# The 32x32 block transpose of VectorE takes over the turns of the delta rule's inverse

### Which function is being tuned?

```python
    low = jnp.where(tri_strict, jnp.einsum("bnhcd,bnhsd->bnhcs", k_beta, kc) * decay, 0.0)
    a_mat = low + jnp.eye(CHUNK, dtype=jnp.float32)
    ...
    sol = lax.linalg.triangular_solve(a_mat, rhs, left_side=True, lower=True, unit_diagonal=True)
    u, w = sol[..., :DV], sol[..., DV:]
    ...
    def step(state, inp):
        q_i, k_i, u_i, w_i, a_i, gl_i = inp
        v_new = u_i - jnp.einsum("bhck,bhkv->bhcv", w_i, state)
        o_i = (jnp.einsum("bhck,bhkv->bhcv", q_i, state)
               + jnp.einsum("bhcs,bhsv->bhcv", a_i, v_new))
        state = state * gl_i[..., None, None] + jnp.einsum("bhck,bhcv->bhkv", k_i, v_new)
        return state, o_i
```

### What does the change do?

The matrices are block diagonal with blocks of 32 or less until the level of 16 is done, so that a transpose of every 32x32 block by itself turns the whole. The first turn of a step (`XT_t` to `X_t`) and those behind levels 0 to 3 are now one VectorE transpose of 128x512 each. Behind level 4 (blocks of 64) only the two blocks off the diagonal are turned, by two transposes of 32 partitions x 4 heads x 32. TensorE's six `turn` calls of a step and ScalarE's six copies of their banks are gone, with their semaphores. VectorE waits for its own update of `X_t` before it transposes. `r_ready` is waited for at the last level instead of the first.

```diff
@@ -817,8 +817,6 @@
                     if n == 2:
                         pe.wait_ge(S["q_conv"], 2)
                     turn(G[1], tok_t).then_inc(S["q_turned"], 1)
-                pe.wait_ge(S["xt0_ready"], n + 1)
-                turn(G[0], XT_t).then_inc(S["x0_turned"], 1)
                 run(stream, more[1])
                 for l in range(NL):
                     if l == 0:
@@ -827,7 +825,6 @@
                         pe.wait_ge(S["x0_ready"], n + 1)
                     else:
                         pe.wait_ge(S["x_ready"], n * (NL - 1) + l)
-                        turn(G[3], X_t).then_inc(S["xt_turned"], 1)
                     if l < N_MASKED:
                         pe.wait_ge(S["upb_ready"], n * N_MASKED + l + 1)
                     elif l < NL - 1:
@@ -847,7 +844,7 @@
                         sum_squares(GRP + 1 + n)
                     if l:
                         pe.wait_ge(S["xt_ready"], n * (NL - 1) + l)
-                    else:
+                    if l == NL - 1:
                         pe.wait_ge(S["r_ready"], n + 1)
                     pe.wait_ge(S["ys_ready"], n * NL + l + 1)
                     b = LEVELS[l]
@@ -1284,15 +1281,10 @@
                     o = slice(h * P, (h + 1) * P)
                     last = A(R_t[:, o], G[4][:, o], ACT.Copy, scale=sc[:, 8 + h:9 + h])
                 last.then_inc(S["ks_evac"], 1)
-                act.wait_ge(S["x0_turned"], n + 1)
-                A(X_t, G[0][:, :], ACT.Copy).then_inc(S["x0_ready"], 1)
                 act.wait_ge(S["up_ready"], n + 1)
                 A(heads(up32[0:32, :])[:, :, 32:64], heads(Up_t[0:32, :])[:, :, 32:64], ACT.Copy)
                 A(heads(up32[64:96, :])[:, :, 96:128], heads(Up_t[64:96, :])[:, :, 96:128], ACT.Copy).then_inc(S["up32_ready"], 1)
                 for l in range(NL):
-                    if l:
-                        act.wait_ge(S["xt_turned"], n * (NL - 1) + l)
-                        A(XT_t, G[3][:, :], ACT.Copy).then_inc(S["xt_ready"], 1)
                     act.wait_ge(S["y_done"], n * NL + l + 1)
                     if l < NL - 1:
                         A(Ys_t, G[2][:, :], ACT.Copy).then_inc(S["ys_ready"], 1)
@@ -1889,7 +1881,8 @@
                     ins.then_inc(S["up_ready"], 1)
                 v.wait_ge(S["up_ready"], n + 1)
                 ch(TT(heads(XT_t), heads(Up_t), over_heads(cs(C_MU)), ALU.mult))
-                TT(heads(XT_t), over_heads(ident), heads(XT_t), ALU.subtract).then_inc(S["xt0_ready"], 1)
+                ch(TT(heads(XT_t), over_heads(ident), heads(XT_t), ALU.subtract))
+                nc.vector.transpose(X_t, XT_t).then_inc(S["x0_ready"], 1)
                 level_mask(0)
                 level_mask(1)
                 if last_c:
@@ -1912,12 +1905,18 @@
                         return bank[:, 0:256].rearrange("p (n b) -> p n b", b=b)
 
                     v.wait_ge(S["z_done"], n * NL + l + 1)
-                    if l:
-                        v.wait_ge(S["x_ready"], n * (NL - 1) + l)
-                    else:
+                    if l == 0:
                         v.wait_ge(S["x0_ready"], n + 1)
                     if l < NL - 1:
                         TT(half(X_t, 0), half(X_t, 0), packed(G[4]), ALU.subtract).then_inc(S["x_ready"], 1)
+                        v.wait_ge(S["x_ready"], n * (NL - 1) + l + 1)
+                        if b < 32:
+                            nc.vector.transpose(XT_t, X_t).then_inc(S["xt_ready"], 1)
+                        else:
+                            for q in (0, 64):
+                                turned = nc.vector.transpose(heads(XT_t[q:q + 32, :])[:, :, q + 32:q + 64],
+                                                             heads(X_t[q + 32:q + 64, :])[:, :, q:q + 32])
+                            turned.then_inc(S["xt_ready"], 1)
                     else:
                         TT(half(XT_t[0:64, :], 1), half(XT_t[0:64, :], 1), packed(G[3][0:64, :]), ALU.subtract)\
                             .then_inc(S["xt_final"], 1)
```

More of the change, by code:

```diff
@@ L358, in build @@
             step_in rows_read d_ready er_ready qdec_ready scores_done tok_done tok_evac ks_done ks_evac up_ready attn_ready
-            xt0_ready x0_turned x0_ready r_ready xt_turned xt_ready x_ready upb_ready up32_ready y_done ys_ready z_done xt_final xr_done vn_ready vnt_ready kv_done s_decayed state_ready
+            x0_ready r_ready xt_ready x_ready upb_ready up32_ready y_done ys_ready z_done xt_final xr_done vn_ready vnt_ready kv_done s_decayed state_ready
             o_done oss_ready ygdn_ready
```

### What does the profiler show before the change?

The page is one execution under the profiler, slowest core; times in us unless marked ns, Lnnn a source line. Parts: engine busy times, 40 slices in busy tenths (PEclk is TensorE's granted clock), DMA queues, the critical chain, the costliest instruction groups (busy, mean ns, idle before and its releaser), DMA issues.

```text
span 1308.3 us, 14554 instructions; the slowest of 8 cores (1292.0 to 1308.3 us)
## 1 busy us (share of the span) xinstructions
PE 1133.0 (87%) x5502; PEld 838.2 (64%) x5502; DVE 982.4 (75%) x1189; ACT 680.1 (52%) x945; POOL 22.1 (2%) x40
## 2 busy tenths in 40 slices
PE   4177769899999898999998787998999999998986
PEld 4166557687878776888786675755555656554443
DVE  2588859845676666576657667589899999989897
ACT  5122236656353547524233113376787877767666
POOL 2100000000000000000001000000000000000000
PEclk9677779888889999999999888998999999999999
DMA  9898962636464657466657888899999999999995
GB/s 271 243 303 259 297 183 95 170 107 191 139 169 144 207 168 210 160 193 208 215 171 235 283 303 288 277 321 323 324 335 335 337 332 333 339 326 342 331 343 175
DMA packets 149397, 326.55 MB, mean 250 GB/s; under 512 B 6114, under 2 KB 61714, under 8 KB 143118
## 3 DMA queue, kind: packets, MB, share of 16 engines
q1 hardware_dynamic: 147280, 320.00, 75.8%
q0 software_dynamic: 2016, 5.60, 2.5%
q10 hardware_dynamic: 32, 0.03, 0.0%
HBM read 325.05 MB, written 0.56 MB: 249 GB/s over the span
## 4 chain that ended last, share of the span: by engine, by line
PE 43%; DVE 24%; DMA 21%; ACT 5%; issue 4%; SPq 3%; DVEq 0%; ACTq 0%; POOLq 0%
DVE w_lo L1591 11%; DMA raw<-w_ada 7%; PE acc L613 5%; PE acc L615 5%; PE acc L617 4%; DMA raw_ffn<-w_up 4%; DVE ada_one L1631 4%; PE G L643 3%; SPq L535 3%; PE acc L1064 2%; DMA raw_ffn<-w_down 2%; PE nbG L861 2%; DMA raw<-w_in 2%; PE acc L1065 2%; PE acc L1066 2%
## 5 line engine op out<-in xcount | busy, mean ns | idle before, releaser
L1108 ACT ACTIVATE w_hi<-raw 128x1024 fp32r<-128x1024 f32 x154 | 158.9, 1054 | 176.0 <-DMA raw<-w_in 146.6
L1591 DVE TENSOR_TENSOR w_lo<-raw,w_hi 128x1024 fp32r<-128x1024 f32 x154 | 185.5, 1219 | 63.1 <-ACT w_hi L1108 62.3
L1591 DVE TENSOR_TENSOR w_lo<-raw_ffn,w_hi 128x1024 fp32r<-128x1024 f32 x174 | 207.6, 1221 | 21.8 <-ACT w_hi L1108 21.0
L1108 ACT ACTIVATE w_hi<-raw_ffn 128x1024 fp32r<-128x1024 f32 x174 | 179.7, 1056 | 62.2 <-DMA raw_ffn<-w_up 16.8
L613 PE MATMUL acc<-x_hi,w_hi 128*128 128x512 f32 x416 | 175.9, 423 | 10.7 <-DVE w_lo L1591 9.3
L615 PE MATMUL acc<-x_lo,w_hi 128*128 128x512 f32 x416 | 174.9, 420 | 0.0
L617 PE MATMUL acc<-x_hi,w_lo 128*128 128x512 f32 x416 | 172.6, 415 | 0.0
L1631 DVE SCALAR_TENSOR_TENSOR ada_one<-raw,cond,ada_one 128x1024 f32<-128x1024 f32 x102 | 130.7, 1282 | 22.2 <-DMA raw<-w_ada 19.1
L613 PEld LDWEIGHTS acc<-x_hi,w_hi 128*128 128x128 f32 x416 | 83.3, 200 | 28.6 <-issue 12.0
L1082 PE MATMUL G<-w_hi,hid 128*128 128x512 f32 x176 | 77.0, 437 | 18.6 <-DVE w_lo L1591 18.4
L615 PEld LDWEIGHTS acc<-x_lo,w_hi 128*128 128x128 f32 x416 | 83.7, 201 | 14.3 <-issue 0.5
(11 more groups left out here) (396 smaller groups left out, 2090.0 us busy)
## 6 DMA issues: line engine op xcount, KB each, us to landing
raw<-w_ada SPq DMA_DIRECT2D x63, 1024.0 KB, 7.0
raw_ffn<-w_up SPq DMA_DIRECT2D x53, 1024.0 KB, 22.0
raw<-w_in SPq DMA_DIRECT2D x44, 1024.0 KB, 7.8
raw_ffn<-w_down SPq DMA_DIRECT2D x25, 1024.0 KB, 26.7
raw<-w_up SPq DMA_DIRECT2D x19, 1024.0 KB, 22.2
kv<-w_ada SPq DMA_DIRECT2D x30, 512.0 KB, 10.5
raw<-w_ada SPq DMA_DIRECT2D x26, 512.0 KB, 12.9
kv<-w_in SPq DMA_DIRECT2D x12, 1024.0 KB, 9.1
```

Of the source, the lines that this page charges most:

```text
L1108: A(part_at(w_hi, part), src_of(part), ACT.Copy).then_inc(S["hi_ready"], 1)
L1591: TT(part_at(w_lo, part), src_of(part), part_at(w_hi, part).bitcast(F32), ALU.subtract)\
```

### How fast was the old version?

| | |
|---|---|
| time, median of 3 runs | 1301.66 us (1301.32 to 1303.66) |
| time of the profiled execution | 1310.13 us |
| its span, slowest core (6) | 1308.3 us |
| spans of the 8 cores | 1292.0 to 1308.3 us |
| mean granted clock of TensorE, dies 0 and 1 | 0.943, 0.933 |
| busy: TensorE, VectorE, ScalarE, GpSimd | 87%, 75%, 52%, 2% |
| delta rule's steps | about 285 to 690 us |
| copies of the turned X to `XT_t` (ScalarE, L1295) | 40, mean 593 ns |
| updates of `X_t` (VectorE, L1920) | 40, mean 422 ns, 77.7 us idle before them |

### What happened to the run time?

Faster: a run takes 0.66% less time than it did.

With the change the kernel took 1296.22 us (median of 6 runs), against 1302.01 us for the kernel before in the same comparison. The ratio is 0.9934, with a 95% interval of 0.9909 to 0.9960: 0.66% faster, or 8.6 us. It is formed from fast runs alone (one of the six with the change was slow, 1359.86 us) and is not the quotient of the two medians, which is 0.9956, or 5.8 us. In a second comparison on another chip the ratio was 0.9923 (0.9888 to 0.9958).

The account below looks back on a forecast made before the run. TensorE was taken to set the pace, with its turns on the chain. Gains of 4 x 1.0 us in the first group and 4 x 1.5 us in the second made 10 us: 1292 us, between 1283 and 1304.

Parts of the forecast that it names:

- TensorE sets the pace: In the inversion steps TensorE is busy for 51.31 of 53 us (first head group) and 48.70 of 50 us (second).
- 23.3 us in all: TensorE's six turns a step, on the chain that ended last: 24 x 0.53 + 24 x 0.44 us over both groups.
- four turns of six in the first group: Per step of the first group, 4 turns of 0.53 us on the path less 1.1, about 1.0 us gained.
- ScalarE's copies: ScalarE loses 48 copies of about 0.6 us, done beside TensorE's work, so they give little.
- The estimate of 0.68 us for the large one: One VectorE transpose of 128x512, estimated from the masked product of the same shape; five are added in a step.
- that of 0.4 for the pair: The two small VectorE transposes of a step together, estimated at about 0.4 us.
- the transposes of levels 0 to 2 fit: In levels 0 to 2 VectorE's new transposes fit, as it waits 2.83 us for TensorE before its update.
- about 1.1 us lengthens the step: VectorE's transposes behind levels 3 and 4, where it has a backlog and TensorE waits, lengthen each step by about 1.1 us.
- The fifth step: Like each step of the second group: 6 x 0.44 less 1.1, about 1.5 us shorter, as VectorE's backlog is shorter there.
- The way to the other side: A 128x512 transpose takes 1.36 us, backlog begins at level 2, each step about 1 us longer: 1310 us; slower had chance 0.16.

### Why the prediction came true, and where its steps missed

The forecast was 1292 us, 10 us faster, within 1283 to 1304. Measured was 1296.22 us, and 8.6 us faster by the ratio. (In what follows a step inverts one chunk's matrices in six levels, 0 to 5, and four steps make up a head group.)

**The main cause: TensorE's queue time.** The prediction said that TensorE sets the pace and that the turns, 0.53 and 0.44 us each and 23.3 us in all, stand on the chain. The runs bear this out as the main cause. With the six turns of a step put back as dead work, read by nobody, while VectorE's transposes stayed and ScalarE copied nothing, the ratio went from 0.9934 to 1.0049, 15 us, though on two chips. Within one chip the change with dead turns and no copies had 1.0049, the change with dead copies and no turns 0.9974: at least 9.8 us for the turns. The third step of the second group went from 39.8 to 42.2 us with the turns back. Six turns of 0.44 us are 2.6 us a step, and the undisturbed steps got 2.4 to 2.5 of it. But not all 23.3 us stand on the chain: 10 to 15 us were given. In the second step of the first group six turns more cost only 0.1 us, because behind level 3 TensorE waits for VectorE and, without the turns, loses its clock there as well (8.3 us instead of 7.1 for that stretch). The sum took four turns of six in the first group without a reason, and their 0.53 us came from a core at a clock of 0.81. On a core at full clock a turn took 0.44. The chain of a level in the second group now has nothing between the products and the projection (the chain that ended last, core 1 after the change):

```profile
654.65 0.84 PE nbG L858 x8
655.49 0.28 PE acc L617
655.77 0.23 PE acc L613
656.00 0.24 PE acc L615
656.24 0.23 PE acc L617
656.47 0.23 PE acc L613
656.70 0.89 PE G L643 x8
```

**ScalarE's copies.** The prediction gave them little. With six dead copies a step on ScalarE the ratio was 0.9974, against 0.9934 and 0.9923 for the change. That is 0.4 to 0.5% at overlapping intervals, on chips of different clock. The clean steps were about 0.5 us longer in the second group, but so they were on that chip in a kernel without the copies there, and the first two steps were no longer at all. Beside a full TensorE queue, on one chip, the copies made 0.07% (1.0049 without, 1.0056 with them). So "little" holds; the exact size stays open.

**The price of the transposes.** The estimate of 0.68 us for the large one was right (0.712), that of 0.4 for the pair low (0.61). The net price was sized about right: the kernel before with the transposes added as dead work took 0.56% more, 7.3 us, where the prediction's terms make 8 x 1.1 = 8.8 us. Its place was wrong. The prediction said that the transposes of levels 0 to 2 fit. In the second step of the first group the one behind level 2 doesn't: from that update to the next takes 7.0 us instead of 6.3 on the undisturbed cores, because VectorE is already behind (it normalises q there).

The step of the prediction that failed is "about 1.1 us lengthens the step", for the transposes behind levels 3 and 4. It priced them at their own length, in all 8 steps alike, and had no term for the clock. In the second step of the first group they cost 2.7 to 2.8 us: 58.5 us with both on VectorE, 55.7 with both turned by TensorE again. Half of that is their own work: a core that kept its full clock in a repetition of the change took 57.1 us, 1.4 more than 55.7. The other 1.3 us is the clock: from level 3's update to level 4's that core took 6.98 us, the others 8.3, with the same wait. Over the first group the two late places made 8.0 us (207.0 to 199.0 us), 2.0 a step in the mean and 0.4 to 2.8 by step, although TensorE had 8 turns more to do without them. (The two numbers are from two chips; on the chip of the second the change with dead copies on ScalarE had 207.8.) In the second group's steps 6 and 7 the transposes cost next to nothing: added as dead work they left the median of step 7 at 42.1 us and took that of step 6 from 42.1 to 42.4.

**The fifth step.** It was to become 1.5 us shorter, like the others of its group, and became 1.4 us longer (51.2 to 52.6). The prediction has no row for it and no term for the weights' transfers. From level 3's update to level 4's its median went from 6.6 to 8.5 us. Core 0 before:

```profile
531.68 1.06 ACT L1108 ACTIVATE w_hi<-raw 128x1024 fp32r<-128x1024 f32 x1
...
538.57 1.08 PE L861 MATMUL nbG<-work 128*128 128x64 f32 x8 [1.71 <-ACT work L1298]
```

Core 1 after:

```profile
531.42 1.06 ACT L1105 ACTIVATE w_hi<-raw 128x1024 fp32r<-128x1024 f32 x1 [1.54 <-DMA raw<-w_in]
...
537.82 1.94 PE L858 MATMUL nbG<-work 128*128 128x64 f32 x8 [3.34 <-ACT work L1290]
```

ScalarE stands still for a weight that has not landed, the copy that TensorE needs is behind it in ScalarE's queue, and TensorE waits 3.34 us instead of 1.71 and goes on at half clock. Before, seven cores had no such wait for the weight and one had 0.22 us. With the change all 8 had one, of 0.2 to 4.1 us. With the late turns of the first group on TensorE, where this step is reached sooner still, it was 2.0 to 3.6 us on all 8. So part of what is saved ahead of this place is waited away in it. That the transfer itself is the limit there is the likely reading; no run moved it.

**Luck.** The terms made up for each other. The first group gave about 2 us on the cores that ran at full clock before (208.8 to 207.0) where 4 were forecast, the second 7.2 (180.7 to 173.5) where 6 were, and 3.9 of these came in step 8 alone. That the sum came so near is luck in part.

**Why a late 0.71 us costs more than 0.71 us.** The transpose stands in front of the low half of a weight that TensorE waits for. With the change TensorE waited 2.49 us there instead of 0.59, and soon behind the wait its 512-column products started 0.43 us apart instead of 0.23 for some 3.5 us: from 2.4 to 1.2 GHz, by the ratio of the starts. The second step's mean granted clock was 0.94 to 0.97 on all cores in the change's first run, and 1.00 on all with the late turns back on TensorE, whose wait was 1.78 us. The Trainium skill, page "TensorE: Matmul & The Clock Gate", section "HAM oscillation — how this bites in real kernels", tells of a kernel in which each wait for data between bursts of products drops the clock, and the next burst starts cold. The trace agrees in the drop (0.63 us a product, 0.40 ahead of the wait of 2.49 us), but here the first two products behind the wait still ran at full speed, and on two cores of a repetition the same wait cost no clock at that place.

**The way to the other side.** Its condition, a transpose of 1.36 us, was not met: it takes 0.712.

**A part that wasn't forecast.** Step 8 went from 45.0 to 41.1 us, more than its six turns. Before, TensorE's chain on core 0 had products 0.43 us apart behind sixteen one-column products there, and a turn of 0.85 us:

```profile
652.08 1.68 PE nbG L661 x16
653.76 0.98 PE nbG L861 x8
654.74 0.53 PE acc L615
655.27 0.43 PE acc L617
...
656.98 0.85 PE G L594 x4
```

After the change they follow at 0.23 us on core 1. Two cores of before had a whole clock in this step and took 43.9 and 44.0 us, the other six 45.3 to 45.4 at 0.96, so that on those six 1.4 us is the clock. In the second comparison's trace five of the cores had a step 8 of 42.6 us or more at a granted clock of 0.90 to 0.96, the others 41.0 to 41.4, so that this part, about 1.5 us, comes and goes and isn't owed to the change with certainty.

### What carries over to other kernels?

Where one engine sets the pace, work that leaves its queue is worth its own time there, even if nobody waited for it, up to the place where another engine or a transfer is the later one (0.1 us for six turns in the second step). Work moved to another engine is free where that engine idles and dear where its result is already late. So choose the engine by the place in the step and not by the kind of work: here the early transposes belong on VectorE and the last two of each step of the first group on TensorE, and that split had the lowest ratio of this study (0.9894, 0.9853 to 0.9934; it touches the change's interval, on another chip). Before an instruction is put ahead of something that TensorE waits for, add the clock to its price: look in the timeline whether the products behind the wait are longer. And read the plan from a core at full clock: the core whose rows the prediction used had a clock of 0.81 in the first group, and VectorE idle for 18 us of a window of 53; on the six others it was idle for 12 to 16 us of the same window.

### What did the runs show of the hardware?

- The same wait doesn't always cost the clock. With the change a wait of 2.49 us in the second step was followed by half clock on 14 of 16 cores of two runs, and not on the other two. With turns and transposes both in the queue a wait of 2.03 to 2.05 us was followed by it on one core of 16. With only the level 3 turn back on TensorE, cores 0 and 3 both waited 1.90 us in the second step. Core 3 went on at 0.63 us a product from 1.3 us later, core 0 at 0.40, and the steps took 58.1 and 56.5 us.
- A turn of 128x128 in float32 costs 0.11 us of TensorE's chain (0.44 us for four), and VectorE takes 0.178 us for the same area (0.712 for four). The Trainium skill, page "VectorE: DVE Perf Modes", section "The three transpose paths", has VectorE ahead, 311 ns to 390, for one of bf16. In a full queue of float32 the measured order is the other way round, and the measurement decides. What it says of the layout, 32x32 blocks turned each by itself, is what the change rests on.
- Two cores of one die ran the first two steps of the profiled execution before at a granted clock of 0.81 (products 0.26 us apart instead of 0.23), and these steps took 36.2 and 62.9 us instead of 32.0 and 56.7. The slowest core of that page was one of them, so its windows showed TensorE busier than it was on the other six (51.31 us of 53, against 48.0 to 49.7).
- Useless work in TensorE's queue can cost nothing where it keeps the clock. With six dead turns a step the second step took 58.6 us, next to 58.5 with the change, as the stretch behind level 3 ran at full clock on seven of 8 cores (7.1 us instead of 8.3).
